# First FFN: three pieces of the last modulation part move from ahead of a down block to ahead of a pair's seventh product

### What is the reference?

```python
mod = (c_act @ w_ada[l] + b_ada[l])[:, None, :]
shift1, scale1, gate1, shift2, scale2, gate2 = jnp.split(mod, 6, axis=-1)
...
h2 = rms_norm(x, norm2_w[l]) * (1.0 + scale2) + shift2
ffn = (jax.nn.silu(h2 @ w_gate[l]) * (h2 @ w_up[l])) @ w_down[l]
x = x + gate2 * ffn
```

### What does the change do?

The pieces 21, 22 and 23 are tied to the seventh product of the three pairs (`("pair", q, 6)`) in place of the down blocks 2, 5 and 7. In `LOADS` each piece thus stands directly behind that down block's load rather than directly ahead of it. On VectorE, `accumulate` runs directly ahead of the low half of the seventh product rather than of the down block.

```diff
-MODS_LATE = {(0, "gate", 2): 20, (0, "down", 2): 21, (0, "down", 5): 22, (0, "down", 7): 23}
+MODS_LATE = {(0, "gate", 2): 20, (0, "pair", 0, 6): 21, (0, "pair", 1, 6): 22, (0, "pair", 2, 6): 23}
```

### What did one profiled run look like?

How to read it: one execution, slowest core, us unless ns; L and a number is a source line. 1 busy time by engine, 2 the same in 40 slices (tenths; PEclk the granted TensorE clock), 3 DMA queues, 4 the chain that set the end, 5 groups by cost and what they waited for, 6 DMA issues and landing times.

```text
span 956.1 us, 15251 instructions
## 1 busy us (share of the span) xinstructions
PE 942.1 (99%) x6383; PEld 812.3 (85%) x6383; DVE 743.2 (78%) x841; ACT 540.4 (57%) x687; POOL 63.7 (7%) x60
## 2 busy tenths in 40 slices
PE   8999999999999999999999999999999999999997
PEld 5799888988878788999888888889999888888886
DVE  2699978878887887787669987777776668987874
ACT  3584467466546465634265664657655656655554
POOL 0000660000100000100000000010000000000000
PEclk9999979999999999999999999999999999999999
DMA  9877224766798878556536878778653464978761
GB/s 338 298 255 284 72 84 140 271 219 253 174 354 213 315 182 309 208 181 212 202 115 166 269 214 272 214 212 288 257 170 128 144 218 142 259 217 269 216 176 44
DMA packets 41555, 204.54 MB, mean 214 GB/s; under 512 B 3408, under 2 KB 5904, under 8 KB 25744
## 3 DMA queue, kind: packets, MB, share of 16 engines
q1 hardware_dynamic: 35024, 180.37, 52.0%
q0 software_dynamic: 5760, 22.05, 12.4%
q10 hardware_dynamic: 704, 1.17, 0.4%
HBM read 202.49 MB, written 1.07 MB: 213 GB/s over the span
## 4 chain that ended last, share of the span: by engine, by line
PE 88%; DVE 6%; ACT 2%; DMA 1%; issue 1%; POOL 1%; SPq 0%; DVEq 0%; POOLq 0%; ACTq 0%
PE bank L2179 44%; PE acc L2179 41%; PE bank L2830 2%; DMA X_inv<-stream 1%; DVE w_lo L1419 1%; POOL X_inv L839 1%; PE bank L2576 1%; ACT w_hi L933 0%; DVE scores L1443 0%; DVE XT L1725 0%; PE bank L2281 0%; PE acc L2281 0%; PE bank L2286 0%; PE bank L2453 0%; DVE qkT L1713 0%
## 5 line engine op out<-in xcount | busy, mean ns | idle before, releaser
L1419 DVE TENSOR_TENSOR w_lo<-raw,w_hi 128x2048 fp32r<-128x2048 f32 x125 | 284.5, 2288 | 51.0 <-ACT w_hi L933 50.7
L933 ACT ACTIVATE w_hi<-raw 128x2048 fp32r<-128x2048 f32 x125 | 237.4, 1911 | 66.1 <-PE acc L2179 41.5
L2179 PE MATMUL bank<-w_hi,h_parts 128*128 128x512 f32 x696 | 225.0, 393 | 0.0
L2179 PE MATMUL acc<-h_parts,w_hi 128*128 128x256 f32 x928 | 169.7, 285 | 1.3 <-DVE h_parts L1471 0.7
L2179 PEld LDWEIGHTS bank<-w_hi,h_parts 128*128 128x128 f32 x696 | 130.7, 188 | 29.7 <-DVE h_parts L1496 1.5
L2179 PEld LDWEIGHTS acc<-h_parts,w_hi 128*128 128x128 f32 x928 | 142.3, 188 | 5.7 <-DVE w_lo L1541 2.1
L2179 PE MATMUL bank<-w_lo,h_parts 128*128 128x512 f32 x348 | 135.6, 390 | 0.0
L2179 PE MATMUL acc<-h_parts,w_lo 128*128 128x256 f32 x464 | 130.6, 281 | 0.0
L2179 PE MATMUL acc<-w_hi,o_hi 128*128 128x512 f32 x296 | 117.3, 396 | 1.8 <-DVE w_lo L1419 1.8
L2179 PE MATMUL acc<-w_hi,o_lo 128*128 128x512 f32 x296 | 115.4, 390 | 0.0
L2179 PE MATMUL acc<-w_lo,o_hi 128*128 128x512 f32 x296 | 115.3, 390 | 0.0
(11 more groups left out here) (412 smaller groups left out, 1353.7 us busy)
## 6 DMA issues: line engine op xcount, KB each, us to landing
raw<-stream SPq DMA_DIRECT2D x141, 1024.0 KB, 5.1
t_tables<-stream SPq DMA_DIRECT2D x9, 1024.0 KB, 5.9
x_res<-stream SPq DMA_DIRECT2D x9, 1024.0 KB, 8.1
x_res<-stream POOLq DMA_DIRECT2D x9, 1024.0 KB, 8.7
t_tables<-stream POOLq DMA_DIRECT2D x9, 1024.0 KB, 10.5
raw<-stream SPq DMA_DIRECT2D x6, 512.0 KB, 10.5
AT<-stream SPq DMA_DIRECT2D x2, 1024.0 KB, 11.6
qkT<-stream SPq DMA_DIRECT2D x2, 1024.0 KB, 13.0
```

The lines of the kernel that those rows point to most:

```text
L933: act.activation(split_tile((w_hi, w_hi2), w), split_source(w), ACT.Copy).then_inc(s.hi_ready, 1)
L1419: dve.tensor_tensor(split_tile((w_lo, w_lo2), w), split_source(w), split_tile((w_hi, w_hi2), w), ALU.subtract).then_inc(s.lo_ready, 1)
L2179: return pe.matmul(o, l, r, start=start, stop=stop, skip_group_check=True)
```

### How fast was the old version?

| what | before |
|---|---|
| median of 3 runs | 955.33 us |
| profiled execution, its own time | 958.16 us |
| its span | 956.1 us |
| TensorE (PE) busy | 942.1 us, 99% |
| VectorE (DVE) busy | 743.2 us, 78% |
| ScalarE (ACT) busy | 540.4 us, 57% |
| granted TensorE clock, mean | 0.994 of full speed |
| first pair: the low half of up block 5 ends; TensorE goes on at | 275.5; 275.6 us |
| second pair: the low half of up block 8 ends; TensorE goes on at | 324.0; 324.1 us |
| first pair: ScalarE starts on the seventh product's weights, after a DMA | 266.87 us |

### What happened to the run time?

The edit hardly moved the run time (+0.17%).

The changed kernel takes 956.12 us (median of 22 runs) beside 954.05 us for the kernel before in the same session (22 runs): a ratio of the means of 1.0017, 95% interval 1.0009 to 1.0025, or 0.9 to 2.4 us slower (the means are 1.6 us apart, the medians 2.1). The profiled execution took 956.41 us, its span is 954.6 us.

A forecast was written before the change was run, and what follows sets the result against it. The prediction took TensorE to bound the first FFN, with VectorE close behind where the change acts. Delays of 0.6 and 1.3 us less 0.8 saved made 1.1 us slower: 956.6 us, range 954.0 to 959.6.

The forecast's parts named there:

- All three waits of TensorE ahead of the down blocks go: First FFN, low halves of the three down blocks: waits of 0.83, 0.15 and 0.83 us vanish, 1.8 us saved.
- VectorE cannot use the time it gained: Ahead of the second `up_sum`, VectorE waits for the pair's fifth product: 0.6 us idle in first pair, 1.3 in second.
- TensorE resumes at the gate block 0.6 and 1.3 us later than before: Behind the first two pairs, VectorE works back to back to the up block's low half, delaying TensorE 0.6 and 1.3 us.
- the 36 products: Second pair before the change: said to run without a break only because VectorE's low half came just in time.
- the way to 961 us: `chain[1]` load ahead: up block and adding load 2 us late in two pairs; slower by over 0.5% given 0.10.
- Behind the third pair the 0.83 us stay saved: No gate block follows the third pair, only a down block with slack, so its 0.83 us stays saved.
- Sum: Whole kernel: 0.6 + 1.3 - 0.8 = 1.1 us slower, the rest keeping its order.

### Why was the prediction right?

The forecast, 956.6 us and 1.1 us slower, met 956.12 us and a ratio of 1.0017 (0.9 to 2.4 us slower). The main cause of the measured outcome is what it named: each piece's 2.5 us of VectorE was moved from ahead of a wait of TensorE to behind a wait of VectorE, so that in the first two pairs the time saved at the down block was lost, and more, at the gate block. With the pieces cut to 64 of their 1024 columns, and nothing else changed, the second pair's loss of 1.36 us against the kernel before turned into a gain of 0.68.

That the time itself came so close is in part luck. The forecast started from 955.33 us, the median of three runs, and 1.1 us on top of that make 956.4; its 956.6 has 0.2 us that no step accounts for. The kernel before then measured 954.05 us. The base was thus 1.3 us too high and the forecast change 0.5 too small (1.1 against 1.6 by the means), and the two errors partly cancel. The step-by-step account below does not rest on this.

- **All three waits of TensorE ahead of the down blocks go.** Right: TensorE idled 0.83, 0.15 and 0.83 us there, and not at all after. Their worth was mis-sized at 1.8 us in sum. A down block's 24 products take 5.44 us in a run without break and took 5.68, 5.72 and 5.68 us behind these waits; with that added, an estimate is 2.6 us. In the third pair, with the pieces cut short and so no wait left, 1.07 us came back for an idle time of 0.83.
- **VectorE cannot use the time it gained: 0.6 us idle in the first pair, 1.3 in the second.** Right: 0.55 and 1.23 us, each spent waiting for the fifth product.
- **TensorE resumes at the gate block 0.6 and 1.3 us later than before.** The second pair was right (1.36). The forecast read the 36 products there as unbroken before the change; they took 8.45 us, against 8.20 with the pieces cut short, so VectorE did not come just in time but some 0.25 us late already. As the forecast counts the delay from VectorE's end, its 1.3 stands. The first pair lost 0.79 us, and there the cause is double. With the load of `chain[1]` put back behind that of the up block the loss was 0.64 us, with the pieces cut short 0.73, with both a gain of 0.49: VectorE's work and the late load each held the up block's low half back to nearly the same moment, so removing one showed almost nothing. That two loads would be late in two pairs had been named as the way to 961 us. Of this the up block's came late, 7.6 us from issue to landing, and held VectorE up in the first pair only; the adding load did not, as ScalarE started on its weights 14.53 us behind the first pair's transposes, against 14.65 before. Nearly all of the delay lay in the shadow of VectorE's, and 0.15 us were left of it.
- **Behind the third pair the 0.83 us stay saved.** Right in kind: with only that piece moved, the first two pairs ran as before and the third kept 0.72 us. Two terms that the forecast left out nearly cancel in this: the wait had cost 1.07 us, not 0.83, and 0.35 were given back because the low half of the seventh product now came just too late for TensorE.
- **Sum.** 0.6 + 1.3 - 0.8 = 1.1 us was forecast, 0.79 + 1.36 - 0.72 = 1.43 us measured in the traces.

Why VectorE had no slack is a matter of plain durations: a low half takes 2.29 us here and three stand between the second `up_sum` and the gate block. The Trainium skill, "VectorE: DVE Perf Modes", in its section on the errata ("The TRN2 errata — SBUF-src ops pay a fixed extra latency per instruction"), gives (N + 151)/0.96 ns for an adding `tensor_tensor` in fp32, 2291 ns at 2048 columns; the mean of this trace's subtractions is 2286 ns, so it agrees.

For the late load, the Trainium skill, "DMA: Bandwidth & Descriptors", section "Queues, rings and completion order", says that each DMA engine takes the descriptors of one ring in order. The runs fit that: with `chain[1]` issued first, on the same queue of SyncE, the up block's load took 7.6 us, and with it issued behind 5.8 us, and ScalarE did not have to wait for the up block at all. Whether the order or the mere sharing of the DMA engines made it late, no run here separates.

### What carries over to other kernels?

Work of a busy engine that is moved across one of its own waits does not keep its price: before the wait it may have filled time that is idle afterwards (0.55 and 1.23 us here), and behind it it delays whatever comes next. Look for the next point at which the bottleneck waits for that engine, and move the work past that point too (which was not tried here) or not at all; in the third pair, where no gate block follows, the same move gained 0.7 us. And when removing a suspect changes nothing, remove it together with the second suspect before acquitting it: in the first pair each alone gave back 0.15 us or less, both gave 1.3.

### What did the runs show of the hardware that was not expected?

A wait of TensorE cost more than the idle time shown beside it: behind the third pair's wait of 0.83 us, 1.07 us came back when it was gone. In the chain of waits, 24 products that take 5.44 us in an unbroken run took 5.68 to 5.78 us when they began behind a wait, even one of 0.15 us (5.72 us in the kernel before). Part of this is only the way in which the profile draws a product. In an unbroken run a product (one matmul of 128x512) starts every 0.23 us but is drawn 0.39 us long, so an idle time is counted from 0.16 us after the next one could have started. From start to start, the 24 products behind a wait took 5.53 us (267.14 to 272.67, down block of the first pair before) to 5.62 us (323.19 to 328.81, gate block 8 of the changed kernel): 0.1 to 0.2 us of real slowing, with the granted clock at 1.00 throughout.
